# More of the first quarter's one-hots on ScalarE, thinner first steps, a later start of the second tile's choice

## The chip, the cores and the metric

One core of one Trainium2 chip runs the whole program. The metric is the device time of one execution in microseconds. The engines are named as the profile names them: PE is TensorE (matmuls), PEld its weight loads, DVE is VectorE, ACT is ScalarE, POOL is GpSimd and SP is SyncE. Each works its own list of instructions in order; they meet through semaphores.

## The reference

Two transformer blocks of 512 tokens and width 1024 follow each other, each with a mixer (gated linear attention in the first; retention and stick-breaking attention in the second) and then a PEER feed-forward part. The change touches only the latter, which is the same in both blocks:

```
q = x @ w_q                                  # 8 heads, two halves of 128
s = q . sub_keys                             # 128 scores per half
s_top, i_top = top_k(s, 16)                  # for each half
cand = s_top[first] + s_top[second]          # 16 x 16 pairs
best, pos = top_k(cand, 16)                  # 16 experts per head
expert = i_first * 128 + i_second            # of 128 * 128 experts
g = softmax(best)
act = gelu(x . u[expert])
y = sum over the 128 chosen of g * act * v[expert]
```

Every token picks 8 x 16 = 128 experts out of 16384, and each expert is one row of `u` and one row of `v`, 1024 float32 each.

## The kernel before

The 512 tokens are four tiles of 128. In each block's expert phase tiles 0 and 1 are *gathered*: POOL fetches the chosen rows of `u` and `v` by indirect DMA, one row per partition and 512 KB at a time, and DVE multiplies and sums them. Tiles 2 and 3 are *dense*: for each of 128 blocks e of 128 experts (one first key), PE computes all 128 products of the 256 dense tokens with `u` (`first_product`, 16 matmuls), ACT applies GELU (`block_gelu`, into a ring of 20 buffers after the first eight), DVE multiplies with the gates (`weigh_block`), and PE multiplies with `v` (`second_product`, 8 matmuls, summed over all 128 blocks in four PSUM banks). `first_product` alternates between two banks, and for block e waits until the GELU of block e-2 has read its bank. SP loads the blocks of `u` and `v` by four buffers each.

The gates of the dense tokens are a 128 x 128 table per token, and PE makes it too, as a product of one-hots of the second key and gate-weighted one-hots of the first. That is done in four *quarters* of 32 first keys. A quarter has 64 *batches* of four tokens, and four batches are one *wide*. For a batch PE does 12 matmuls (`gates_of_batch`). It needs:

- the first-key one-hots of the wide (`first_keys`, DVE, lines 1770 and 1772, four instructions, two buffers),
- the second-key one-hots of the batch, in a ring of four. Either DVE makes them with one comparison (`second_keys`, line 1782), or ACT does with four `Abs` (line 1207) and one `Relu` (line 1210) (`hit_batch`). `by_scalar` says which of the two.

When the four batches of a wide are used, ACT copies the PSUM bank to SBUF (`copy_gates`, line 1217), and that copy frees the bank for the wide after the next. `weigh_block` of the first block of a quarter waits for the quarter's 16 copies.

The order of work is written out in two parts. First come all batches of the first quarter, with the first products of blocks 8 to 23 between them and eleven *units* of gathered work on DVE. A unit is four gathered rows of `u` (`score_rows`, line 1840) or of `v` (`add_rows`, line 1860). Then come 128 *steps*. In step e PE does the first product of block e+16 (from step 8 on; before, these blocks are already there), the second product of block e, and the batches of the later three quarters up to `batches_due(e)`. In its step e ACT does, in this order, the GELUs of the units of DVE's step e-1, the GELU of block e+15, the one-hots up to `batches_due(e + 1)`, and the copies up to `copies_due(e)`. In its step e DVE does the weighing of block e+3, first-key one-hots up to `spreads_due(e)` wides, the pieces of the second tile's expert choice up to `pieces_due(e)` (41 pieces, of 128-wide and 64-wide maxima, index searches and one-hots) and the units up to `units_due(e)`. The table of units is worked out from the other functions by `unit_table`: it spreads the 117 remaining units over the steps by what PE has and what DVE has besides.

Of the kernel before, what the change touches and what calls it, by code (L numbers as in the profile page):

```python
# [35 lines left out]
AHEAD = 16  # L36
EARLY = 24
# [42 lines left out]

def by_scalar(q, n):

    return q > 0 or n % 3 == 0


def scalar_batches(layer, q, n):

    return sum(by_scalar(a, b) for a in range(QUARTERS) for b in range(BATCHES)) * layer \
        + sum(by_scalar(a, b) for a in range(q) for b in range(BATCHES)) + sum(by_scalar(q, b) for b in range(n))
# [8 lines left out]
PIECES = 5 * PAIR_PIECES + 1  # L98
EXP_PIECE = PIECES - 5
FIRST_UNITS = 11  # L100
LATER = (QUARTERS - 1) * BATCHES


def batches_due(e):

    return 0 if e < 0 else min(LATER, 2 * e + 4 + min(4, e // 2))


def spreads_due(e):

    return 0 if e < 0 else -(-batches_due(e + 1) // 4)


def copies_due(e):

    return 0 if e < 0 else min(LATER // 4, (e + 1) // 2 + 1)


def blocks_before(n):
# [3 lines left out]

def pieces_due(e):

    return min(PIECES, (e + 1) * 5 // 6)


def first_units(n):
# [4 lines left out]
def unit_table():  # L134

    room = []
    for e in range(NKEY - 2):
        pe = 3.45 * (1 + (EARLY <= e + AHEAD < NKEY)) + 0.37 * (batches_due(e) - batches_due(e - 1))
        other = 0.61 + 1.69 * (spreads_due(e) - spreads_due(e - 1)) + 1.25 * (pieces_due(e) - pieces_due(e - 1))
        room.append((pe, other))  # L140
    share = ((4 * GROUPS - FIRST_UNITS) * 5.15 + sum(v[1] for v in room)) / sum(v[0] for v in room)
    done, table = 0.0, []
    for pe, other in room:
        done += max(0.0, share * pe - other)
        table.append(done)
    return [FIRST_UNITS + round((4 * GROUPS - FIRST_UNITS) * v / done) for v in table]
# [64 lines left out]
def build(nc, a, out, mod_dram, x_dram, two_pi):  # L211
    with ExitStack() as ctx:
# [407 lines left out]
        def _(pe):  # L620
# [138 lines left out]
            def gates_of_batch(layer, q, n):  # L759

                m = (layer * QUARTERS + q) * WIDES + n // 4
                if by_scalar(q, n):
                    pe.wait_ge(hit_ready, scalar_batches(layer, q, n + 1))
                else:
                    pe.wait_ge(hit_by_vector, vector_batches(layer, q, n + 1))
                if n % 4 == 0:
                    pe.wait_ge(ga_ready, m + 1)
                    if q == 0 and n < 8:
                        pe.wait_ge(picks_copied, len(DENSE) * (layer + 1))
                    else:  # L770
                        pe.wait_ge(ga_copied, m - 1)
                for j in range(BATCH):
                    t = n % 4 * BATCH + j
                    for r in range(3):
                        last = nc.tensor.matmul(ps[6 + n // 4 % 2][:, t * QA:(t + 1) * QA], hits[n % HITS][:, j * P:(j + 1) * P],  # L775
                                                hot[n // 4 % 2][:, r, n % 4, :, j], start=r == 0, stop=r == 2)
                last.then_inc(ga_used, 1)
# [11 lines left out]
            def dense_experts(layer):  # L789

                for n in range(BATCHES):
                    gates_of_batch(layer, 0, n)
                    for e in range(blocks_before(n), blocks_before(n + 1)):
                        first_product(layer, e)
                for e in range(NKEY):
                    if EARLY <= e + AHEAD < NKEY:
                        first_product(layer, e + AHEAD)
                    second_product(layer, e)
                    for n in range(batches_due(e - 1), batches_due(e)):
                        gates_of_batch(layer, 1 + n // BATCHES, n % BATCHES)  # L800
                if layer == 0:
                    pe.wait_ge(x_ready, NT)
# [180 lines left out]
        def _(act):  # L983
# [260 lines left out]
            def dense_acts(layer):  # L1244
# [16 lines left out]
                for e in range(NKEY):  # L1261
                    for u in range(units_due(e - 2), units_due(e - 1)):
                        unit_gelu(layer, u)
                    if EARLY <= e + AHEAD - 1 < NKEY:
                        block_gelu(layer, e + AHEAD - 1)
                    for n in range(batches_due(e) if e else 0, batches_due(e + 1)):
                        hit_batch(layer, 1 + n // BATCHES, n % BATCHES)
                    for m in range(copies_due(e - 1), copies_due(e)):
                        copy_gates(layer, 1 + m // WIDES, m % WIDES)
                    if e and pieces_due(e - 2) <= EXP_PIECE < pieces_due(e - 1):  # L1270
                        gate_exp(1)
                    if layer == 0 and e and units_due(e - 2) < 2 * GROUPS + 1 <= units_due(e - 1):
                        seen.next(x_ready)
                        squares(0)
# [78 lines left out]
        def _(dve):  # L1353
# [367 lines left out]
            def peer(layer):  # L1721
# [83 lines left out]
                for e in range(NKEY):  # L1805
                    if e + WEIGHED < NKEY:
                        weigh_block(e + WEIGHED)
                    for m in range(spreads_due(e - 1), spreads_due(e)):
                        first_keys(1 + m // WIDES, m % WIDES)
                    for _ in range(pieces_due(e - 1), pieces_due(e)):  # L1810
                        next(chooser)
                    for n in range(units_due(e - 1), units_due(e)):
                        run_unit(layer, n)
# [267 lines left out]
```

## Time and profile before

| | us |
|---|---|
| median of 3 runs | 3347.74 |
| lowest and highest | 3345.48, 3353.01 |
| the profiled execution | 3350.17 |
| its span, first to last instruction | 3348.4 |

| engine | busy us | share of the span |
|---|---|---|
| PE | 3096.9 | 92% |
| DVE | 2462.3 | 74% |
| ACT | 1311.1 | 39% |
| POOL | 1342.1 | 40% |

The mean granted clock of TensorE over the span is 0.961 of full speed. The program moves 931.23 MB by DMA, 278 GB/s over the span. The expert phases last from about 598 to 1650 us and from about 2288 us to the end. A share of busy time is a mean over stages with different limits, so the rows below are taken stage by stage. "Idle before" in brackets is the time in which the engine stood before an instruction, with what ended it.

### The profile page before, as it was taken

The page shows a single profiled execution, that of the slowest core. Times are in us where ns is not written, and L with a number is a line of the kernel's source. Part 1 is how long each engine was busy: PE and PEld are TensorE (multiplying, and loading weights), DVE is VectorE, ACT ScalarE, POOL GpSimd, SP SyncE. Part 2 cuts the span into 40 slices and gives each one's busy share as a digit, 9 for nine tenths or more (in the row PEclk, how much of TensorE's full clock was granted, in tenths as well). Part 3 has the DMA queues.
Part 4 walks back from the last instruction along what each step waited for, and adds up shares of the span by engine and source line. Part 5 has one row for each costly group of instructions (what it writes and reads, how often), then busy time and mean ns, then how long its engine had stood idle before and what let it go on. Part 6 is the DMA issues. An engine that isn't in the chain of part 4 may idle for free. (4 is left out here: it accounts for less than half of the span.)

```text
span 3348.4 us, 46062 instructions
## 1 busy us (share of the span) xinstructions
PE 3096.9 (92%) x16440; PEld 2061.0 (62%) x16440; DVE 2462.3 (74%) x5627; ACT 1311.1 (39%) x3317; POOL 1342.1 (40%) x1040
## 2 busy tenths in 40 slices
PE   7999899789999998989699999997899999999887
PEld 2466488656666666655344554786666666666553
DVE  5874369979799788877721253599888898788777
ACT  3232122476556555500101162224675565555100
POOL 0000000536566677767300000005356567667765
PEclk9999999899999999999899989998899999999999
DMA  8510262869999999999812101527789999999998
GB/s 293 186 51 26 95 226 70 302 221 391 387 372 400 409 398 409 409 409 409 340 56 82 59 11 38 201 70 269 249 341 392 368 399 408 396 409 409 409 409 346
DMA packets 282683, 931.23 MB, mean 278 GB/s; under 512 B 31804, under 2 KB 32460, under 8 KB 281944
## 3 DMA queue, kind: packets, MB, share of 16 engines
q0 software_dynamic: 147840, 536.96, 41.1%
q1 hardware_dynamic: 134616, 391.34, 31.1%
q8 instruction: 131, 2.15, 0.3%
q14 instruction: 96, 0.79, 0.1%
HBM read 921.87 MB, written 6.32 MB: 277 GB/s over the span
## 5 line engine op out<-in xcount | busy, mean ns | idle before, releaser
L739 PE MATMUL psum<-hT,mod 128*128 128x256 f32 x4096 | 983.0, 395 | 56.5 <-ACT big L1197 52.7
L739 PEld LDWEIGHTS psum<-hT,mod 128*128 128x128 f32 x4096 | 791.7, 198 | 182.4 <-issue 76.1
L1207 ACT ACTIVATE levels<-key_numbers,hT 128x128 bf16<-128x128 f32 x1712 | 541.7, 388 | 318.2 <-PE psum L775 318.2
L1860 DVE SCALAR_TENSOR_TENSOR tmp<-w,small,tmp 128x1024 f32<-128x1024 f32 x339 | 435.8, 1285 | 68.1 <-DMA w<-in_peer_up,tmp 32.9
L2035 POOL DMA_INDIRECT w<-in_peer_u,tmp x172 | 237.3, 1380 | 595.0 <-DVEq L1688 457.8
L1840 DVE CUSTOM_DVE_ANT_0 w<-w,hn 128x1024 f32<-128x1024 f32 x342 | 408.8, 1224 | 70.2 <-DMA w<-in_peer_u,tmp 36.6
L2035 POOL DMA_INDIRECT big<-in_peer_down,tmp x86 | 116.1, 1350 | 722.3 <-DVEq L1688 645.2
L749 PE MATMUL psum<-rows,big 128*128 128x512 f32 x768 | 345.4, 593 | 4.1 <-DVE big L1793 4.1
L775 PEld LDWEIGHTS psum<-x,levels 128*128 128x128 bf16 x6144 | 226.7, 101 | 187.6 <-issue 133.2
L775 PE MATMUL psum<-x,levels 128*128 128x32 bf16 x6144 | 238.3, 196 | 70.3 <-issue 30.8
L1223 ACT ACTIVATE small<-small 128x4 f32<-128x4 f32 x128 | 26.3, 205 | 641.3 <-DVE small L1840 641.2
L2035 POOL DMA_INDIRECT w<-in_peer_down,tmp x170 | 231.4, 1361 | 113.9 <-DVE small L1840 70.3
L1210 ACT ACTIVATE levels<-levels 128x512 bf16<-128x512 bf16 x428 | 269.7, 630 | 13.5
L2035 POOL DMA_INDIRECT w<-in_peer_v,tmp x172 | 213.0, 1238 | 136.1 <-DVE tmp L1860 93.7
L2035 POOL DMA_INDIRECT w<-in_peer_up,tmp x170 | 212.3, 1249 | 117.8 <-DVE tmp L1860 74.8
L1860 DVE SCALAR_TENSOR_TENSOR tmp<-big,small,tmp 128x1024 f32<-128x1024 f32 x169 | 217.2, 1285 | 36.0 <-DMA big<-in_peer_v,tmp 17.4
L749 PEld LDWEIGHTS psum<-rows,big 128*128 128x128 f32 x768 | 145.4, 190 | 155.6 <-issue 151.5
L1840 DVE CUSTOM_DVE_ANT_0 big<-big,hn 128x1024 f32<-128x1024 f32 x170 | 204.2, 1224 | 29.7 <-DMA big<-in_peer_down,tmp 15.7
L749 PE MATMUL psum<-tmp,big 128*128 128x512 f32 x384 | 173.1, 593 | 5.5 <-DVE big L1793 5.5
L749 PE MATMUL psum<-srow,big 128*128 128x512 f32 x384 | 172.6, 592 | 0.0
L1217 ACT ACTIVATE big<-psum 128x512 f32<-128x512 f32 x128 | 135.9, 1062 | 63.5 <-PE psum L775 63.3
L1793 DVE TENSOR_TENSOR big<-big 128x256 f32<-128x256 f32 x192 | 115.3, 606 | 54.9 <-ACT big L1217 52.0
(324 smaller groups left out, 4278.7 us busy)
## 6 DMA issues: line engine op xcount, KB each, us to landing
mod<-in_uT SPq DMA_DIRECT2D x256, 512.0 KB, 6.8
rows<-in_peer_v SPq DMA_DIRECT2D x64, 512.0 KB, 6.8
rows<-in_peer_up SPq DMA_DIRECT2D x64, 512.0 KB, 6.8
w<-in_w_in SPq DMA_DIRECT2D x14, 2048.0 KB, 8.3
srow<-in_peer_v SPq DMA_DIRECT2D x32, 512.0 KB
tmp<-in_peer_v SPq DMA_DIRECT2D x32, 512.0 KB
srow<-in_peer_up SPq DMA_DIRECT2D x32, 512.0 KB
tmp<-in_peer_up SPq DMA_DIRECT2D x32, 512.0 KB
```

The lines of the kernel that those rows point to most:

```text
L739: last = nc.tensor.matmul(ps[4 + e % 2][:, 0:ND], ub[e % UV][:, k, :], hT[:, k, ND:SEQ], start=k == 0, stop=k == KC - 1)
L749: last = nc.tensor.matmul(y_dense[n][:, c * 512:(c + 1) * 512], zg(e)[:, n * P:(n + 1) * P], vb[e % UV][:, c * 512:(c + 1) * 512], start=e ...
L775: last = nc.tensor.matmul(ps[6 + n // 4 % 2][:, t * QA:(t + 1) * QA], hits[n % HITS][:, j * P:(j + 1) * P], hot[n // 4 % 2][:, r, n % 4, : ...
L1207: last = nc.scalar.activation(hits[n % HITS][:, j * P:(j + 1) * P], keyno, ACT.Abs, bias=nibT[:, n * BATCH + j:n * BATCH + j + 1])
L1210: nc.scalar.activation(hits[n % HITS], hits[n % HITS], ACT.Relu, scale=-1.0, bias=1.0).then_inc(hit_ready, 1)
L1217: nc.scalar.activation(gates[q % 2][:, :, 2 * m:2 * m + 2, :], ps[6 + m % 2].rearrange("p (j i a) -> p a j i", a=QA, i=8), ACT.Copy).then_ ...
L1223: nc.scalar.activation(g8[g % 2], a8[g % 2], ACT.Gelu).then_inc(act_out, 1)
L1793: tt(z, z, gates[q % 2][:, j, :, :], ALU.mult).then_inc(blk_ready, 1)
L1840: nc.vector.tensor_tensor_reduce(out=row, in0=row, in1=hn[:, g // GROUPS, :], scale=1.0, scalar=0.0, op0=ALU.mult, op1=ALU.add, accum_out= ...
L1860: last = stt(y, row, c8[g % 2][:, b:b + 1], y, ALU.mult, ALU.add)
L2035: nc.gpsimd.indirect_dma_start(ring[n % ROWS], None, table, bass.IndirectOffsetOnAxis(idx[:, c:c + 1], 0))\
```

## The change

Three things are different. `by_scalar` gives ACT every second batch of the first quarter instead of every third. `batches_due` gives one batch a step in steps 1 to 7, and about 2.6 a step from there until it meets the old schedule at step 24. `copies_due` is limited further by a quarter of the batches due at the next step. `pieces_due` lets the second tile's choice start at step 8, one piece a step. `spreads_due` and `unit_table` are unchanged, but work on the new numbers.

```diff
 def by_scalar(q, n):
 
-    return q > 0 or n % 3 == 0
+    return q > 0 or n % 2 == 0
...
 def batches_due(e):
 
-    return 0 if e < 0 else min(LATER, 2 * e + 4 + min(4, e // 2))
+    short = EARLY - AHEAD
+    if e < short:
+        return 0 if e < 0 else 4 + e
+    return min(LATER, 2 * e + 8, 4 + short + (e - short + 1) * 13 // 5)
...
 def copies_due(e):
 
-    return 0 if e < 0 else min(LATER // 4, (e + 1) // 2 + 1)
+    return 0 if e < 0 else min(LATER // 4, (e + 1) // 2 + 1, batches_due(e + 1) // 4)
...
 def pieces_due(e):
 
-    return min(PIECES, (e + 1) * 5 // 6)
+    return max(0, min(PIECES, e + 1 - (EARLY - AHEAD)))
```

`EARLY` is 24, `AHEAD` 16, `LATER` 192 and `PIECES` 41.

## Rows read from the trace of the kernel before

**Rows 1.** Windows, stretches of both phases: stretch, length, busy per engine, clock, DMA
```profile
core 0: us, PE busy (x) PEld busy (x) DVE busy (x) ACT busy (x) POOL busy (x), PEclk, DMA share, GB/s
598.00:707.00 109.00, 90.66 (x1011) 78.25 (x1012) 103.67 (x180) 56.37 (x136) 64.94 (x51) 0.88 0.89 323
707.00:755.00 48.00, 43.20 (x333) 24.36 (x332) 31.93 (x89) 43.43 (x117) 10.56 (x8) 0.93 0.49 163
755.00:887.00 132.00, 132.00 (x831) 90.86 (x830) 116.02 (x260) 82.06 (x220) 83.29 (x64) 1.00 1.01 399
887.00:1170.00 283.00, 283.00 (x1747) 194.72 (x1746) 240.94 (x456) 168.75 (x443) 176.12 (x136) 1.00 0.99 389
1170.00:1640.00 470.00, 437.06 (x2096) 281.01 (x2095) 380.39 (x543) 144.98 (x401) 323.81 (x250) 0.97 1.02 406
...
2397.00:2445.00 48.00, 43.20 (x370) 25.03 (x366) 31.21 (x88) 43.01 (x114) 10.56 (x8) 0.96 0.49 162
```

**Rows 2.** Timeline, DVE, first quarter: start, length, instruction
```profile
688.61 0.42 DVE L1770 TENSOR_TENSOR x<-x,hT 128x512 bf16<-128x512 bf16 x1
...
690.20 1.89 DVE L1782 TENSOR_TENSOR levels<-key_numbers,hT 128x512 bf16<-128x512 bf16 x3
692.01 0.15 DVE L1851 TENSOR_TENSOR small<-small,tmp 128x4 f32<-128x4 f32 x1
```

**Rows 3.** Timeline, ACT, steps 0 to 3
```profile
710.50 1.26 ACT L1207 ACTIVATE levels<-key_numbers,hT 128x128 bf16<-128x128 f32 x4
711.79 0.63 ACT L1210 ACTIVATE levels<-levels 128x512 bf16<-128x512 bf16 x1
712.33 1.26 ACT L1207 ACTIVATE levels<-key_numbers,hT 128x128 bf16<-128x128 f32 x4
...
729.50 1.07 ACT L1217 ACTIVATE big<-psum 128x512 f32<-128x512 f32 x1 [1.64 <-PE psum L775]
```

**Rows 4.** Timeline, PE, steps 0 to 8
```profile
717.97 0.55 PE L775 MATMUL psum<-x,levels 128*128 128x32 bf16 x12 [1.28 <-ACT levels L1210]
718.36 6.07 PE L749 MATMUL psum<-rows,x 128*128 128x512 f32 x8
724.26 0.93 PE L775 MATMUL psum<-x,levels 128*128 128x32 bf16 x24
...
728.54 1.31 PE L775 MATMUL psum<-x,levels 128*128 128x32 bf16 x36
...
754.60 3.70 PE L739 MATMUL psum<-hT,mod 128*128 128x256 f32 x16
```

**Rows 5.** Timeline, PE, a full step
```profile
882.26 3.60 PE L749 MATMUL psum<-rows,big 128*128 128x512 f32 x8
885.69 0.93 PE L775 MATMUL psum<-x,levels 128*128 128x32 bf16 x24
886.46 3.70 PE L739 MATMUL psum<-hT,mod 128*128 128x256 f32 x16
```

**Rows 6.** Timeline, DVE, its waits at the seams of the quarters
```profile
921.95 0.60 DVE L1793 TENSOR_TENSOR big<-big 128x256 f32<-128x256 f32 x1 [13.18 <-ACT big L1217]
...
1169.47 0.60 DVE L1793 TENSOR_TENSOR big<-big 128x256 f32<-128x256 f32 x1 [12.12 <-ACT big L1217]
```

**Rows 7.** The page, part 5, gathered rows on DVE: count, busy, mean ns, idle before
```profile
L1860 DVE SCALAR_TENSOR_TENSOR tmp<-w,small,tmp 128x1024 f32<-128x1024 f32 x339 | 435.8, 1285 | 68.1 <-DMA w<-in_peer_up,tmp 32.9
```

**Rows 8.** Timeline, ACT, a copy and the GELU behind it
```profile
781.68 1.06 ACT L1217 ACTIVATE big<-psum 128x512 f32<-128x512 f32 x1
782.55 0.41 ACT L1197 ACTIVATE big<-psum 128x256 f32<-128x256 f32 x1
```

**Rows 9.** Timeline, PE, gaps and the product behind each
```profile
635.91 1.15 PE L775 MATMUL psum<-x,levels 128*128 128x32 bf16 x24 [2.05 <-DVE levels L1782]
636.89 5.39 PE L739 MATMUL psum<-hT,mod 128*128 128x256 f32 x16
...
1260.80 3.69 PE L739 MATMUL psum<-hT,mod 128*128 128x256 f32 x16 [2.29 <-ACT big L1197]
...
1336.95 5.68 PE L739 MATMUL psum<-hT,mod 128*128 128x256 f32 x16 [5.11 <-ACT big L1197]
```

## The prediction, made before the changed kernel was run

> **What bounds the kernel now.** I first cut one expert phase at its seams and read busy time per stretch [rows 1], then on each engine the rows around the seams in order of time.
>
> The first quarter's gates (598 to 707 us) belong to DVE: 103.67 us busy of 109, while ACT has 56.37 and PE idles. The ten instructions I need from it are the second-key one-hots; three in a row take 1.81 us from start to start (690.20 to 692.01), 0.60 us each, though one alone lasts 0.69 [rows 2].
>
> Steps 0 to 7 (707 to 755) belong to ACT: 43.43 of 48 us busy, DMA share only 0.49. Its four `Abs` and one `Relu` per batch repeat every 1.83 us (710.50 to 712.33) [rows 3], and PE stands before the gate products until they are there: 1.28 us at 717.97 [rows 4].
>
> From step 8 PE is busy without a gap (132.00 of 132, then 283.00 of 283). A step is a first product (3.54 us), a second product (3.43, 882.26 to 885.69) and two batches of gate products (0.77, so 0.385 each, 885.69 to 886.46) [rows 1, 5]. DMA shows 1.01 as well, so which of the two decides? DVE answers: at both quarter seams it stands for PE's gates by way of ACT's copies, 13.18 us until 921.95 and 12.12 us until 1169.47 [rows 6]. Whatever DVE and the gathers win before that is given away there, and only PE's progress counts. After 1170 PE has idle time and DMA is full (406 GB/s) [rows 1]; that stretch holds the same bytes before and after the change, so it moves by as much as the seam at 1169 moves. The second phase has the same picture (its step 0 to 7 stretch starts at 2397 in [rows 1]: ACT 43.01 of 48). So each term below is a shift of PE's clock per phase, taken twice.
>
> **Term 1, one-hots by parity.** Before, 22 of the 64 batches of the first quarter are ACT's and 42 DVE's; after, 32 and 32. DVE loses 10 x 0.60 = 6.0 us of a stretch in which it is the bound. ACT gains 10 x 1.83 = 18.3 us; 56 + 18 = 74 us of the remaining 103, so on the sum ACT still hides. In detail: the ring holds four batches, ACT's hit 4k+2 follows the copy that waits for batch 4k-1, which needs some 0.2 + 0.87 + 0.3 + 1.83 = 3.2 us, and PE fills that with a first product of 3.54. The bounds are no gain (ACT and DVE in lockstep) and -6.9 (ten times the full 0.69). I take -6.0, the nearest row being the pitch.
>
> The Trainium skill, page "ScalarE: Activation LUTs", section "Rules for kernel authors", says to give `relu` and the like to VectorE and not to ScalarE. The rows agree on the price (1.83 against 0.60 us). Taken as a verdict it speaks against this edit, and makes term 1 a loss if ACT sets the pace; by the rows ACT has room, so I don't follow it.
>
> **Term 2, thin steps 0 to 7.** Batches due go from 4, 6, 9, 11, 14, 16, 19, 21 to 4, 5, ... 11. Step 0 stays: four batches behind ACT, until 718.36. From there to 754.60 steps 1 to 7 took 36.24 us for 17 batches [rows 4]. After, step 1's product (5.90, 718.36 to 724.26, at the low clock) and one batch, then six steps of 3.43 + 0.385 = 3.82: 5.90 + 0.39 + 22.9 = 29.2 us. ACT needs 1.83 per step and two copies, and is no longer the bound. Saved: 7.0 us. Beside it DVE has four gathered units where it had two (four rows each, up to 1.29 us a row [rows 7], some 20 us), eight weighings of 0.6 [rows 6] and four first-key spreads of 1.6 (688.61 to 690.20) [rows 2]: 32 us, against 29 + 8 of PE, and weighing runs three steps ahead. Bounds: -9.5 (step 1's product at the 3.43 us of a full clock) and -4 if rows or DVE come late.
>
> **Term 3, the ten batches come back.** At step 24 both schedules have 56 batches. From step 8 PE does 45 instead of 35: +10 x 0.385 = +3.85 us. Nothing hides it, as PE is the bound; no other bound applies.
>
> **Term 4, a new wait in steps 8 to 21.** After, batches due at steps 7 to 20 are 11, 14, 17, 19, 22, 25, 27, 30, 32, 35, 38, 40, 43, 45, and copies due at e are the smaller of (e+1)//2+1 and a quarter of the batches due at e+1. A copy at ACT's step e thus often waits for a batch that PE makes only at the end of step e+1. That is so at e = 8, 10, 11, 13, 14, 16, 17, 19: copy 4 wants 16 batches with 14 due, copy 5 wants 20 with 19, and so on. Before, copies from step 5 on never wanted more than was due in their own step.
>
> Queued behind that copy on ACT is the GELU of block e+16, and PE's step e+2 opens with a first product that waits for exactly that GELU to free its bank. Before, the GELU was done some 11 us ahead (782.55 for the product that opens twelve steps of 7.73 before 886.46, at 793.7) [rows 8]. The chain after the wanted batch: 0.19 us until the copy starts (batch ended near 729.31, copy at 729.50 after a wait of 1.64) [rows 3, 4], 0.87 from copy to GELU, 0.41 the GELU [rows 8]: about 1.5 us. Of this the batches still to come in that step hide 0.385 each; they are 1, 2, 1, 2, 0, 2, 0, 1, together 9. So 8 x 1.5 - 9 x 0.385 = +8.5 us, eight stalls of 0.7 to 1.5. ACT's later hits still come in time (two or three, 3.7 to 5.5 us, in a step of 8), as do DVE's spreads, which wait for PE at e = 8 and 11 but stay within the three steps of lead. Bounds: 0 (all hidden) and +12 (nothing of it hidden); I take 8.5.
>
> **Term 5, the second tile's choice** starts at step 8 and ends at step 49 instead of 48; its rows are wanted near step 60. DVE does the same work with three pieces fewer before the first seam. Nothing, covered by the 13.18 us of waiting; without that cover it would be a piece or a unit, 1 to 5 us. The unit table runs one ahead up to step 29 and is equal from 30, so nothing is left of it at 1169.
>
> **Sum** per phase -6.0 - 7.0 + 3.85 + 8.5 = -0.7 us; twice -1.4. The profiled execution took 3350.17 us, 3348.4 of it span, and lies 2.4 over the median of 3347.74; I put the difference on the median: 3346.3.
>
> **Rivals.** *A, the copies' wait costs nothing*: the GELU gets by or the stall is filled. Then -9.2 per phase, -18.4: 3329. For it: terms 1 to 3 stand on good rows and no stall of this kind is in the trace in a full step. Against: ACT works in order and nothing else fills PE. 0.2, and some 0.07 for partial stalls that still leave more than 6.7 us.
>
> *B, the clock falls (slower)*. After a gap of 2.05 us in the first quarter the product took 5.39 instead of 3.70, the low level of 1.2 GHz for a part of it [rows 9]. If half of the eight stalls do that: 4 x 1.7 = 6.8 per phase, +13.6 in all, less the 1.4: 3360. It decides from two such falls per phase on. Against it: with PE otherwise full a gap of 2.29 at 1260.80 left the product at 3.69, and only 5.11 at 1336.95 brought 5.68. 0.12.
>
> The Trainium skill, page "TensorE: Matmul & The Clock Gate", section "A second HAM failure mode: psum-queue depth-cycling", warns that many short idles between groups of matmuls make the clock swing. By it B is the likely course; the rows near 1260 don't bear it out.
>
> *C, the first quarter gains nothing (slower)*: ACT's hits and copies pace PE. Then +5.3 per phase, 3358. For: the ring is four deep and PE already stops for hits. Against: 74 of 103. 0.11.
>
> *D, the gathers decide throughout*: two more units are done by step 8, eight gathers of 0.5 MB, 4.2 MB or 10 us at 406 GB/s, and would count in full on top of the sum: -21.4, 3326. Against: both waits of [rows 6]. 0.02.
>
> **How the numbers follow.** About 0.2%, 6.7 us, is what a measurement can tell from no change. The forecast holds 0.48, with own range 3340 to 3354; A with its partial form and D 0.29; B and C 0.23. The range goes to A on one side and B on the other: 3329 to 3361.
>
> **What would show it.** Right: second-key one-hots x32 on DVE in the first quarter, which ends 6 us sooner; steps 1 to 7 in 29 us; then eight idles of 0.7 to 1.5 us of PE before the first product, released by ACT's GELU, in steps 10, 12, 13, 15, 16, 18, 19 and 21, each with a copy just ahead of the GELU; the two seams within 2 us of 922 and 1169. Wrong: no such idles (A), products of 5 us behind them (B), DVE or PE waiting for ACT's `Relu` in the first quarter (C), or the waits of DVE at the seams gone, by which the time would no longer be PE's.

## The result and the profile after

The changed kernel took 3358.32 us (median of 8 runs, 3356.35 to 3361.96), the kernel before 3350.31 beside it. The ratio is 1.0023, with a 95% interval of 1.0012 to 1.0034: slower by a fifth of a per cent, where I had forecast no change (-1.4 us). The time lies in the range, the sign is not the forecast's. Repeated, the ratio was 1.0017 (1.0008 to 1.0026).

First the same stretches as in [rows 1]:

```profile
core 0: us, PE busy (x) PEld busy (x) DVE busy (x) ACT busy (x) POOL busy (x), PEclk, DMA share, GB/s
598.00:707.00 109.00, 91.62 (x1028) 79.19 (x1029) 102.64 (x182) 75.75 (x192) 65.69 (x52) 0.90 0.90 330
707.00:755.00 48.00, 45.11 (x271) 25.34 (x270) 33.14 (x64) 30.79 (x83) 20.05 (x16) 0.96 0.81 295
755.00:887.00 132.00, 123.71 (x842) 84.91 (x841) 103.85 (x241) 88.87 (x238) 68.36 (x54) 1.00 0.91 339
887.00:1170.00 283.00, 283.00 (x1782) 195.52 (x1779) 246.98 (x490) 171.91 (x451) 180.46 (x139) 1.00 1.00 388
1170.00:1640.00 470.00, 434.53 (x2092) 280.50 (x2091) 377.08 (x539) 146.34 (x402) 331.16 (x250) 0.97 1.02 407
```

ACT has its 19 us more in the first stretch and is no longer full in the second, where DMA has gone from 0.49 to 0.81. The third is the one to look at: 132.00 us of PE have become 123.71, and that at a full clock. PE's timeline shows where, from the phase's first gate product, with lines of steps 1, 2, 8, 9, 10, 12, 16, 17 and 25 (compare [rows 4, 5]):

```profile
601.36 2.00 PE L778 MATMUL psum<-x,levels 128*128 128x32 bf16 x48 [13.49 <-issue]
...
713.79 5.38 PE L752 MATMUL psum<-rows,x 128*128 128x512 f32 x8
719.00 0.54 PE L778 MATMUL psum<-x,levels 128*128 128x32 bf16 x12
719.38 3.68 PE L752 MATMUL psum<-srow,x 128*128 128x512 f32 x8
...
742.75 3.70 PE L742 MATMUL psum<-hT,mod 128*128 128x256 f32 x16
...
757.84 1.31 PE L778 MATMUL psum<-x,levels 128*128 128x32 bf16 x36
760.22 3.69 PE L742 MATMUL psum<-hT,mod 128*128 128x256 f32 x16 [1.06 <-ACT big L1200]
...
776.92 3.69 PE L742 MATMUL psum<-hT,mod 128*128 128x256 f32 x16 [0.70 <-ACT big L1200]
...
812.38 3.69 PE L742 MATMUL psum<-hT,mod 128*128 128x256 f32 x16 [1.44 <-ACT hT L1200]
...
820.50 3.70 PE L742 MATMUL psum<-hT,mod 128*128 128x256 f32 x16
...
887.99 3.70 PE L742 MATMUL psum<-hT,mod 128*128 128x256 f32 x16
```

Steps 1 to 7 take 28.96 us (713.79 to 742.75) for 36.24. Then the first product stands still eight times for ACT's GELU, 8.29 us in all: 1.06, 0.70, 1.12, 0.74, 1.44, 0.74, 1.44, 1.05, in steps 10, 12, 13, 15, 16, 18, 19 and 21. Next comes ACT's timeline around the first of them, beside [rows 3, 8]. The copy (line 1220) waits 2.06 us for PE's gate products, the GELU (line 1200) starts 0.85 us after it and ends at 760.08, and PE's product starts at 760.22, 0.14 us later.

```profile
756.12 0.63 ACT L1213 ACTIVATE levels<-levels 128x512 bf16<-128x512 bf16 x1
758.81 1.05 ACT L1220 ACTIVATE big<-psum 128x512 f32<-128x512 f32 x1 [2.06 <-PE psum L778]
759.66 0.42 ACT L1200 ACTIVATE big<-psum 128x256 f32<-128x256 f32 x1
```

And DVE's waits at the two seams, beside [rows 6]. They end 1.6 and 1.5 us later than before, while the phase began 1.4 us later:

```profile
923.54 0.60 DVE L1796 TENSOR_TENSOR big<-big 128x256 f32<-128x256 f32 x1 [5.30 <-ACT big L1220]
...
1171.01 0.60 DVE L1796 TENSOR_TENSOR big<-big 128x256 f32<-128x256 f32 x1 [8.77 <-ACT big L1220]
```

**A ruler for all traces.** I measured each phase from PE's first gate product (599.99 before, 601.36 after) to the start of step 0, to the end of DVE's wait at the second seam, and to PE's last second product. First phase / second phase, in us:

| kernel | step 0 | second seam | end | both phases |
|---|---|---|---|---|
| before | 110.0 / 112.2 | 569.5 / 570.5 | 1042.8 / 1046.5 | 2089.3 |
| before_again | 109.9 / 112.2 | 569.3 / 570.6 | 1043.6 / 1045.1 | 2088.7 |
| after | 104.1 / 104.7 | 569.7 / 570.1 | 1044.6 / 1045.7 | 2090.3 |
| after_again | 104.6 / 104.6 | 570.0 / 570.0 | 1045.1 / 1046.2 | 2091.3 |
| own_step | 104.0 / 104.7 | 560.1 / 560.5 | 1035.2 / 1036.7 | 2071.8 |
| thin_only | 112.3 / 110.0 | 579.2 / 579.7 | 1052.9 / 1054.2 | 2107.1 |
| scalar_only | 104.1 / 104.8 | 562.8 / 563.4 | 1038.1 / 1037.8 | 2075.9 |
| pieces_only | 112.3 / 112.2 | 570.7 / 570.7 | 1046.1 / 1046.3 | 2092.4 |
| own_early_choice | 104.0 / 104.7 | 560.1 / 560.6 | 1036.6 / 1035.7 | 2072.3 |
| own_three_of_five | 101.7 / 100.9 | 557.5 / 556.7 | 1032.6 / 1033.8 | 2066.4 |

### The profile page after: what moved, and what is told of

It is laid out like the page before. It is cut to its first block and busy times, and to the rows that moved or that the text cites. A ratio compares the mean times of both kernels' runs of the same rounds, so it can differ in the third digit from the quotient of the medians.

```text
span 3355.9 us, 46128 instructions
## 1 busy us (share of the span) xinstructions
PE 3090.6 (92%) x16440; PEld 2056.3 (61%) x16440; DVE 2449.0 (73%) x5607; ACT 1348.2 (40%) x3417; POOL 1343.4 (40%) x1040
## 5 line engine op out<-in xcount | busy, mean ns | idle before, releaser
L1210 ACT ACTIVATE levels<-key_numbers,hT 128x128 bf16<-128x128 f32 x1792 | 567.2, 388 | 285.5 <-PE psum L778 281.2
L1213 ACT ACTIVATE levels<-levels 128x512 bf16<-128x512 bf16 x448 | 282.3, 630 | 14.2
L729 PE MATMUL psum<-hT,w 128*128 128x256 f32 x640 | 144.8, 379 | 0.0
```

The source lines that it names most:

```text
L729: last = nc.tensor.matmul(bank[:, 0:2 * P], w[:, k, c * P:(c + 1) * P], hT[:, k, tokens], start=k == 0, stop=k == KC - 1)
L1210: last = nc.scalar.activation(hits[n % HITS][:, j * P:(j + 1) * P], keyno, ACT.Abs, bias=nibT[:, n * BATCH + j:n * BATCH + j + 1])
L1213: nc.scalar.activation(hits[n % HITS], hits[n % HITS], ACT.Relu, scale=-1.0, bias=1.0).then_inc(hit_ready, 1)
```

## The experiments

The timed ratios are to the kernel before on the same chip. The first four runs were on one chip, where its median was 3352.85 us, and the others on a second one, where it was 3352.26.

**after_again**: no edit.

> The changed kernel once more, unaltered, to see whether its extra time lies in the expert phases. In the first profile of it the two expert phases together were 1.0 us longer than before (+1.8 and -0.8), and 6.5 us of the 7.5 us of difference stood outside them (+1.4 ahead of the first phase, +5.1 between the phases). Theory P (place: the extra time is in the parts whose program did not change): ratio 1.002 again, and again some 5 us between the end of phase one and the start of phase two. Theory N (one profile's accident): the time between the phases is as before within 1 us, and the extra time, if it is there, is found inside the phases.

3358.05 us, ratio 1.0017 (1.0008 to 1.0026). The phases add up to 2091.3 us, 1.0 over the first trace. 651.3 us lie between them, where the first trace had 652.0 and the kernel before 647.0. So theory P's numbers came again; whether the program is the cause is taken up under before_again.

**own_step** takes the new wait away and nothing else:

```diff
-    return 0 if e < 0 else min(LATER // 4, (e + 1) // 2 + 1, batches_due(e + 1) // 4)
+    return 0 if e < 0 else min(LATER // 4, (e + 1) // 2 + 1, batches_due(e) // 4)
```

> The changed kernel with one edit: copies due are a quarter of the batches due in the same step, not in the next, so that no copy waits for a batch of PE's next step. Stall theory (the eight waits of PE for a GELU behind such a copy cost 8.3 us a phase): the idles of PE in steps 10 to 21 are gone and the time is 16 to 17 us below the changed kernel, some 3341, 9 below the kernel before. Rival (DMA is full all along, and an earlier PE only waits for it later): the idles go, but the phase ends no sooner, within 4 us of the changed kernel.

3337.25 us, ratio 0.9954 (0.9941 to 0.9967). That is 20.8 us below the changed kernel in the timed medians and 18.5 to 19.5 in the phases. PE's timeline over steps 9 to 12, where the idle was:

```profile
758.20 1.31 PE L778 MATMUL psum<-x,levels 128*128 128x32 bf16 x36
759.35 3.70 PE L742 MATMUL psum<-hT,mod 128*128 128x256 f32 x16
762.88 3.60 PE L752 MATMUL psum<-srow,hT 128*128 128x512 f32 x8
766.32 0.93 PE L778 MATMUL psum<-x,levels 128*128 128x32 bf16 x24
767.08 3.70 PE L742 MATMUL psum<-hT,mod 128*128 128x256 f32 x16
770.62 3.60 PE L752 MATMUL psum<-tmp,hT 128*128 128x512 f32 x8
774.05 1.31 PE L778 MATMUL psum<-x,levels 128*128 128x32 bf16 x36
775.20 3.70 PE L742 MATMUL psum<-hT,mod 128*128 128x256 f32 x16
```

There is none in any of the steps. The second seam comes 9.5 to 9.9 us sooner and the end of the phase 9.0 to 9.9, so the rival (DMA gives it back) falls. The expected 16 to 17 us were too few, as each wait costs more than the idle that the profile shows (see term 4 below). That one wait turned a gain of 0.46% into a loss.

**thin_only**: the kernel before with the new `batches_due` and `copies_due` alone.

> The kernel before with the thin first eight steps and the limit on the copies alone (one-hots of every third batch by ACT and the choice from the first step, as before). Sum of terms 2, 3 and 4 as the changed kernel's first profile has them: -7.3 + 3.85 + 8.3 = +4.9 us a phase, +9.8 in all: 3360. Rival, that term 4 is hidden where DVE has its 12 more one-hots: -7, 3343.

3370.2 us, ratio 1.0053 (1.0040 to 1.0066), 10 us over what I expected. The stall is there as in the changed kernel (8.38 and 8.37 us), but in this trace TensorE's clock fell behind three of the sixteen idles, which my rival B had in it. PE's timeline, steps 16 and 19 of the first phase and of the second:

```profile
819.49 3.69 PE L742 MATMUL psum<-hT,mod 128*128 128x256 f32 x16 [1.48 <-ACT hT L1200]
...
845.94 5.38 PE L742 MATMUL psum<-hT,mod 128*128 128x256 f32 x16 [1.48 <-ACT big L1200]
...
2521.65 5.38 PE L742 MATMUL psum<-hT,mod 128*128 128x256 f32 x16 [1.48 <-ACT hT L1200]
...
2549.79 5.38 PE L742 MATMUL psum<-hT,mod 128*128 128x256 f32 x16 [1.48 <-ACT big L1200]
```

A product at the full clock takes 3.69 us and here 5.38: 1.7 us each, 5.1 in all. The granted clock over step 19 of the first phase (845.94 to 852.00) was 0.72. With -7.3 and -6.3 for the thin steps (by the changed kernel's rows), 2 x 3.85 for the batches and 2 x 9.6 for the stalls (worked out below) that makes +18.4. The phases show +18.1 over the mean of before's two.

**scalar_only**: the kernel before with `n % 2` alone.

> The kernel before with every second batch's one-hots on ACT in the first quarter and nothing else. By term 1: PE's step 0 is 6 us sooner in each phase, nothing else moves, -12 us: 3338. Rival: the seam at the quarter is shifted, but steps 0 to 7 or the gathers, which then have 6 us less, give it back: within 4 us of the kernel before.

3339.12 us, ratio 0.9961 (0.9949 to 0.9974), 13.7 us less; the phases show -13.1. The second seam comes 6.5 to 7.2 us sooner. The ends come 5 and 8 us sooner, together 13.1 us beside the seams' 13.7, so next to nothing is given back. This one edit is worth most of what the change gave without the wait (own_step, 15.6 us).

**before_again**: no edit.

> The kernel before, unaltered, for a second trace. In its first trace 647.0 us lay between the end of the first expert phase and the start of the second; in the five traces taken since of other kernels, whose program is the same there, 650.5 to 652.0. Theory N (that one profile was a lucky one): about 651 us again, the phases 1043 and 1046 us, the span some 3352. Theory P (the changed program runs that stretch slower): 647 again.

3350.63 us, ratio to other runs of the same kernel 0.9993 (0.9984 to 1.0002). The two phases together repeat within 0.6 us. The stretch between is 649.2 us, neither of the two numbers. Over ten traces of a program that is the same there it took:

| traces | us between the phases |
|---|---|
| first pair: before, after | 647.0, 652.0 |
| first chip: after_again, own_step, scalar_only, thin_only | 651.3, 651.2, 651.5, 650.5 |
| second chip: before_again, pieces_only, own_early_choice, own_three_of_five | 649.2, 647.0, 649.6, 647.4 |

The edits don't sort the numbers: own_early_choice and own_three_of_five hold nearly the whole change and lie with the kernel before. The chip does sort the eight of known chip, 650.5 to 651.5 on one and 647.0 to 649.6 on the other. So after_again and before_again differ in chip as well as in program, and theory P isn't shown. Nor is the chip shown as the cause: no kernel is known to have been traced on both.

Most of the difference between the first pair comes at the start of the stretch, after 22.7 us of idle PE. PE's timeline, the kernel before:

```profile
1665.47 1.94 PE L662 MATMUL psum<-ident,hn 128*128 128x128 f32 x8 [22.74 <-issue]
...
1674.67 13.97 PE L905 MATMUL psum<-w,hT 128*128 128x512 f32 x32 [0.78 <-ACT hT L1002]
1688.48 0.60 PE L662 MATMUL psum<-ident,tmp 128*128 128x128 f32 x4
```

and the changed kernel:

```profile
1668.64 1.94 PE L665 MATMUL psum<-ident,hn 128*128 128x128 f32 x8 [22.71 <-issue]
...
1678.66 16.49 PE L908 MATMUL psum<-w,hT 128*128 128x512 f32 x32 [0.73 <-issue]
1694.99 0.60 PE L665 MATMUL psum<-ident,tmp 128*128 128x128 f32 x4
```

The same 32 matmuls need 13.97 or 16.49 us, by how long the clock stays at its lower level of 1.2 GHz after the idle: from 1680 to 1685 us, within these matmuls, the granted clock is 1.00 in the kernel before and 0.63 in the changed one. What decides that here was not tried.

**pieces_only**: the kernel before with the new `pieces_due` alone.

> The kernel before with the second tile's choice from the ninth step and nothing else. The working of term 5: nothing, within 2 us of the kernel before, seams of the quarters where they were (322 and 570 us from the start of the phase). Rival: choosing later moves DVE's load to where the gathers are full, and the phases end 2 us later each.

3356.59 us, ratio 1.0011 (1.0002 to 1.0020), about 4 us more, where I had expected to stay within 2. Of the 3.4 us in the phases 2.3 are step 0 of the first phase, 112.3 for 110, although no piece comes before it; a product there, at 703.52, fell into the lower clock and took 6.09 us instead of 3.70. The rest lies in the later steps, most of it behind the second seam, and there the traces can be pooled: from that seam to the end the ten phases with the early choice took 474.8 us on average (473.3 to 476.6) and the ten with the late one 475.6 (474.9 to 477.1). So some 0.8 us a phase; the spreads overlap, and it is a hint, not a proof.

**own_early_choice**: own_step with the old `pieces_due`.

> The changed kernel with copies due by the same step's batches (as own_step), and the second tile's choice from the first step again, as before. If the choice's place is free, the time is that of own_step (3337 beside 3353 of the kernel before), within 2 us. Rival: with thin steps of 3.8 us, pieces on top of four units hold up DVE in steps 0 to 7, and PE waits for its first-key one-hots or weighing: 3 to 6 us slower than own_step.

3336.11 us, ratio 0.9948 (0.9934 to 0.9961), 1.1 us under own_step; the phases are 0.5 us longer. Within what can be told, the choice's place is free here, and early pieces don't hold up thin steps: the second seam stays where it was.

**own_three_of_five**: own_step with more of the same medicine.

```diff
-    return q > 0 or n % 2 == 0
+    return q > 0 or n % 5 in (0, 2, 4)
```

> own_step with 39 instead of 32 of the first quarter's 64 batches made by ACT (three of five). DVE loses another 7 x 0.60 = 4.2 us of a stretch that it bounds, ACT has 75.75 us of work there and gets 12.8 more, 89 of 95. If DVE stays the bound: step 0 is 4 us sooner in a phase, 3329 in all. Rival: ACT and the ring of four hits set the pace, and step 0 comes no sooner or later, 3337 to 3345.

3332.37 us, ratio 0.9940 (0.9927 to 0.9954), the fastest version of all. The expectation miscounts: `n % 5 in (0, 2, 4)` gives ACT 38 of the 64 batches, not 39, and DVE makes 26. So DVE loses 6 x 0.60 = 3.6 us, and ACT gains 6 x 1.83 = 11 us, as its 75.75 and 86.60 us show. Step 0 comes 2.3 and 3.8 us sooner than in own_step, 3.1 on average, so DVE's sum nearly holds and the rival (no sooner) falls. Windows of this kernel, as above:

```profile
598.00:707.00 109.00, 89.58 (x1029) 77.46 (x1030) 101.28 (x186) 86.60 (x223) 67.90 (x53) 0.93 0.90 335
707.00:755.00 48.00, 45.12 (x272) 25.51 (x271) 33.48 (x65) 32.96 (x90) 20.21 (x17) 0.96 0.80 293
```

ACT is busy 86.60 us of the first stretch. DVE, done with the quarter's one-hots, then stands 5.36 us for the last copy of the gates in the first phase, where it was 4.17 in own_step, but 4.56 for 4.76 in the second. Whether something other than DVE begins to be the bound is not shown by that.

## Why the prediction was wrong, step by step

**The step that failed** is the size of term 4, which I put at +8.5 us a phase and which measured 9.4 to 9.6. The mechanism was right. In a sum of -0.7, one more microsecond decides the sign. Term 5, put at nothing, is perhaps +0.8 more. These account for the phases; a part of the timed loss beyond them stays open, as told below.

**What bounds the kernel: right.** From the second seam to the end every phase takes 473.3 to 477.1 us whatever comes before it. That was the claim by which each term is a shift of PE's clock. Own_step and scalar_only kept what they had won at the seam to the end, and rival D (gathers decide) falls: units ran ahead by step 8 and brought nothing.

**Term 1, -6.0: right on the first phase, small on the second.** From first gate product to step 1 it was 118.37 before and 112.43 after, -5.9. In the second phase it was -7.5 (120.55 and 113.05). There the kernel before had one more product at the lower clock. PE's timeline, the same place in its first and its second phase:

```profile
701.41 3.70 PE L739 MATMUL psum<-hT,mod 128*128 128x256 f32 x16
...
2390.97 6.04 PE L739 MATMUL psum<-hT,mod 128*128 128x256 f32 x16
```

That product is 2.3 us longer, which is more than the extra 1.6 us of gain. ACT with its 75.75 us stayed hidden, and rival C falls. The rule for `relu` in the Trainium skill (page "ScalarE: Activation LUTs", section "Rules for kernel authors") agrees with the price of one batch, 1.83 against 0.60 us. Taken as a verdict it would have cost the 13.7 us of scalar_only here: what counts is which engine is full.

**Term 2, -7.0: right.** -7.3 in the first phase; -6.3 in the second, whose step 1 was less slow before. DVE's four units fitted.

**Term 3, +3.85: right.** In own_step's stall-free steps the batches stand at 0.385 us each.

**Term 4, +8.5: all eight steps right, the size too small.** The profile shows 8.29 us of idle, but the loss is larger. From step 8 to step 25 PE took 145.24 us for 131.86, 13.4 more; less the 3.85 that leaves 9.5. Taking the wait away gave 9.6 in the first phase. My chain for one wait was too short. From the end of the wanted batch I counted 0.19 us to the copy, 0.87 to the GELU and 0.41 for the GELU, about 1.5, and nothing from the GELU's end to the start of PE's product. That last link takes 0.14 us, and the whole chain 1.61 at step 10 (758.61 to 760.22) and 1.59 to 1.66 at all eight. With 1.62 the prediction's own sum, 8 x 1.62 - 9 x 0.385, gives 9.5. The profile shows less because it counts idle from the end of PE's last matmul, while without a wait the next product starts some 0.17 us before that end: the last gate matmuls of step 8 end at 751.04, and the product of step 9 starts at 750.87.

**Term 5, 0: perhaps +0.8 a phase**, by the pooled traces. The timed run of pieces_only has +4.3 for both phases, and own_early_choice 1.1 us under own_step. The prediction also has the choice's end the wrong way round: by the two `pieces_due` it ends at step 48 after and 49 before. Nothing rested on that.

**The sum.** It was -1.4 for both phases. With each term as measured it is -13.4 - 13.6 + 7.7 + 19.1 = -0.2 at the seams, where the first trace shows +0.2 and -0.4, and with term 5 at 1.6 it is +1.4 at the ends. Over the two traces of each kernel the phases show +1.8. So the phases are 3 us from the forecast, with the other sign.

**What stays open.** The timed runs give +5.2 to +8.0 us, 3 to 6 more than the phases; at the lower ends of the intervals (4.0 and 2.7 us) it is 1 to 2 more. The traces don't say where that lies. Outside the phases the first pair differs by 6.5 us (span less phases, 1259.1 before and 1265.6 after), but these are the lowest and the highest of ten traces, and the second pair has 1263.5 for before_again and 1262.8 for after_again. So the traces taken together don't show that the changed kernel is slower outside the phases, and the rest of the timed loss has no cause found.

**Rivals.** A is what own_step made real: the change without the wait. I had put it at -18.4 us; own_step is 15.6 under the kernel before's 3352.85. B did not happen in the changed kernel (no long product behind any of its idles of up to 1.44 us), and happened three times in thin_only; where I wrote that a gap of 2.29 us at 1260.80 left the clock alone, I read one row as a rule. The Trainium skill (page "TensorE: Matmul & The Clock Gate", section "A second HAM failure mode: psum-queue depth-cycling") warns that frequent short idles between groups of matmuls make the clock swing. Three of thin_only's sixteen idles agree, 5.38 for 3.69 us, and none of the changed kernel's.

**The absolute time**: I stood on the median of three runs, 3347.74. Later medians of the kernel before are 3350.31 (8 runs), 3352.85 (16) and 3352.26 (21).

## What to carry to other kernels

Where an engine works in order, an instruction that waits for another engine's next step makes everything behind it late. Ask of each one that is moved what stands behind it, and compare due times in the same step of both engines; here one `e + 1` for an `e` cost 0.6%. A change of several parts whose terms cancel to nearly nothing is better judged part by part: one part alone was worth 13.7 us, and the sum of them hid it. When a wait is priced as a chain, count it to the start of the instruction that waited, not to the end of the one that releases it. And before a difference between two traces is laid to the change, see how far traces of the same program differ there. The balance between two engines on one job goes by which is full in that stretch, not by which is quicker at one piece.

## What the runs showed of the hardware that was not expected

An idle of 1.48 us in an otherwise full TensorE was followed by a product at the lower clock in three of four cases in thin_only (5.38 for 3.69 us); the eight idles of 1.44 or 1.45 us in the changed kernel's two traces were followed by none. A stop of PE costs some 0.17 us beyond the idle that the profile shows. A stretch whose program did not change ran from 647.0 to 652.0 us; in the first pair 2.5 of the 5.0 us lie in 32 matmuls, by how long the clock stayed low after one idle of 22.7 us.
